# Gate matrices from two fp16 pieces in place of three bf16 pieces

**Trace summary.** How to read it: one execution, slowest core, us unless ns; L and a number is a source line. 1 busy time by engine, 2 the same in 40 slices (tenths; PEclk the granted TensorE clock), 3 DMA queues, 4 the chain that set the end, 5 groups by cost and what they waited for, 6 DMA issues and landing times.

```text
span 1742.5 us, 35738 instructions
## 1 busy us (share of the span) xinstructions
PE 1692.6 (97%) x14079; PEld 1547.7 (89%) x14079; DVE 1233.4 (71%) x3689; ACT 672.8 (39%) x1220; POOL 811.1 (47%) x683
## 2 busy tenths in 40 slices
PE   6999999999999999999999999999999999999996
PEld 2985698899999999999999999998888888888886
DVE  8989833299993999988989870166666666666654
ACT  2323443333334444444444444343333333333334
POOL 1200022345555344444343444477777777777730
PEclk8999999999999999999999999999999999999999
DMA  8555544488998698989988998689999999999981
GB/s 307 141 148 187 135 125 158 158 215 240 243 239 241 205 261 252 251 258 261 266 250 232 265 257 258 216 322 360 395 384 371 364 375 351 375 378 369 371 282 61
DMA packets 307718, 458.61 MB, mean 263 GB/s; under 512 B 27008, under 2 KB 217648, under 8 KB 305504
## 3 DMA queue, kind: packets, MB, share of 16 engines
q1 hardware_dynamic: 273648, 355.86, 65.3%
q0 software_dynamic: 33904, 100.48, 16.1%
HBM read 396.27 MB, written 127.10 MB: 300 GB/s over the span
## 4 chain that ended last, share of the span: by engine, by line
PE 94%; DVE 3%; ACT 2%; issue 1%; POOL 0%; DMA 0%; ACTq 0%; DVEq 0%
PE ps L2041 42%; PE ps L2075 28%; PE ps L1728 8%; PE ps L2014 5%; PE ps L2029 3%; PE ps L1660 1%; PE ps L1927 1%; PE ps L1982 1%; PE ps L1818 1%; PE ps L1869 0%; PE ps L1898 0%; PE ps L1688 0%; PE ps L1803 0%; PE ps L1697 0%; PE ps L1914 0%
## 5 line engine op out<-in xcount | busy, mean ns | idle before, releaser
L2041 PE MATMUL ps<-h,hl 128*128 128x256 f32 (+1 forms) x6144 | 759.5, 284 | 0.0
L2041 PEld LDWEIGHTS ps<-h,hl 128*128 128x128 f32 x6144 | 743.4, 188 | 0.1
L882 ACT ACTIVATE hl<-raw 128x512 fp32r<-128x512 f32 x512 | 322.1, 630 | 661.8 <-PE ps L2041 445.7
L653 POOL TENSOR_TENSOR hl<-raw,hl 128x512 fp32r<-128x512 f32 x260 | 363.9, 1402 | 453.9 <-ACT hl L882 453.6
L2075 PEld LDWEIGHTS ps<-WH,hl 128*128 128x128 f32 x3072 | 474.2, 188 | 40.3 <-issue 38.6
L2075 PE MATMUL ps<-WH,hl 128*128 128x336 f32 x3072 | 488.5, 318 | 1.3 <-ACT actr L915 1.3
L1592 DVE TENSOR_TENSOR hl<-raw,hl 128x512 fp32r<-128x512 f32 x252 | 175.9, 699 | 207.0 <-ACT hl L882 205.7
L1521 DVE TENSOR_SCALAR ohB<-ps,selT,gate_pieces 128x128 bf16<-128x128 bf16 x1008 | 282.5, 336 | 0.0
L661 POOL DMA_INDIRECT gathered_act<-act_spill,act_index x184 | 215.2, 1169 | 62.3 <-issue 55.6
L670 POOL DMA_INDIRECT v_rows_ring<-v_rows,v_row_index x184 | 179.1, 973 | 84.5 <-issue 48.9
L1519 DVE TENSOR_SCALAR ohA<-ps,selT 128x128 bf16<-128x128 bf16 x336 | 93.6, 278 | 34.9 <-PE ps L2029 32.8
(11 more groups left out here) (311 smaller groups left out, 1262.5 us busy)
## 6 DMA issues: line engine op xcount, KB each, us to landing
raw<-in_u SPq DMA_DIRECT2D x128, 512.0 KB, 6.9
v_rows<-in_v SPq DMA_DIRECT2D x128, 512.0 KB, 6.2
raw<-in_v SPq DMA_DIRECT2D x128, 512.0 KB, 7.4
act_spill<-actr SPq DMA_DIRECT2D x128, 260.0 KB, 3.5
raw<-in_w_ada SPq DMA_DIRECT2D x64, 512.0 KB, 3.8
gate_spill<-stage SPq DMA_DIRECT2D x21, 1024.0 KB, 8.1
hring<-act_spill SPq DMA_DIRECT2D x128, 168.0 KB, 5.6
gbp<-gate_spill SPq DMA_DIRECT2D x16, 1344.0 KB, 8.2
```

Source lines behind the costliest of these rows:

```text
L653: pool.tensor_tensor(hl[:, n % 2, 1, c], raw[:, n % NRAW, c], hl[:, n % 2, 0, c].bitcast(F32), ALU.subtract).then_inc(s_wlo, 1)
L882: act.activation(hl[:, n % 2, 0, c], raw[:, n % NRAW, c], ACT.Copy).then_inc(s_whi, 1)
L2041: last = pe.matmul(ps[:, 2 * (m % 2) + h, 0:b - a], hl[:, m % 2, w, q * P:(q + 1) * P], h2[:, r, q, a:b], start=q == 0 and (w, r) == (0, 0 ...
```

**Timings so far.**

- time, median of 3 runs: 1746.84 us (1746.49 to 1746.88)
- time of the profiled execution: 1744.35 us
- span of the profiled execution: 1742.5 us
- TensorE products busy: 1692.6 us, 97% of the span
- VectorE, ScalarE, GpSimd busy: 71%, 39%, 47% of the span
- chain that ended last: TensorE 94%, VectorE 3%, ScalarE 2%, issue 1%
- of the chain: L2041, L2075, L2029: 42%, 28%, 3%
- products of L2029: 1008, from 571.4 to 1055.2 us
- mean granted TensorE clock: 0.991

**Computes.**

```python
idx = jnp.take_along_axis(cand_i, pos, axis=-1)   # i1 * N_KEYS + i2
g = jax.nn.softmax(top_s, axis=-1)
...
ub = jnp.take(u_tab, ib, axis=0)
vb = jnp.take(v_tab, ib, axis=0)
act = jax.nn.gelu(jnp.einsum('tkd,td->tk', ub, xb))
return jnp.einsum('tk,tkd->td', gb * act, vb)
```

**Modification.** The one-hots and their ring become fp16. The gate is multiplied by 32768, and the product is cut into two fp16 pieces in place of three bf16 pieces; a token is then two products in place of three, and VectorE writes two gated one-hots in place of three. ScalarE's copy out of PSUM multiplies by 1/32768. Preparing the pieces is four operations in place of six. The iota that the one-hots are compared with stays in PSUM, read as fp16.

```diff
--- before.py
+++ after.py
@@ -19,7 +19,7 @@
 
 F32 = mybir.dt.float32
 F32R = mybir.dt.float32r
-BF16 = mybir.dt.bfloat16
+HALF = mybir.dt.float16
 U32 = mybir.dt.uint32
 I32 = mybir.dt.int32
 ALU = mybir.AluOpType
@@ -64,7 +64,8 @@
 NGS = ND // GBLK
 GPB = GBLK // 4
 OHR = 12
-NP = 3
+NP = 2
+GSCALE = 32768.0
 GATE0 = 38
 GATE1 = GATE0 + 74
 GCH = 119
@@ -233,7 +234,7 @@
             ga = sb(tk, "gathered_act", [P, NG])
             Wd = sb(tk, "Wd", [P, 2, NGT, 32])
             gp = sb(tk, "gate_pieces", [P, NP, ND])
-            gp16 = sb(tk, "gate_piece_16", [P, ND], BF16)
+            gp16 = sb(tk, "gate_high_half", [P, ND], HALF)
             with ExitStack() as tp:
                 h2 = sb(tp, "h2", [P, 2, KD, T], F32R)
                 with ExitStack() as ts_:
@@ -246,8 +247,8 @@
                     rs = sb(ts_, "rs", [P, 2, NTT * HEADS])
                     expo = sb(ts_, "expo", [P, NTT, NSEL])
                     selv = sb(ts_, "selv", [P, NTT, 3, NSEL])
-                    ohA = sb(ts_, "ohA", [P, OHR, P], BF16)
-                    ohB = sb(ts_, "ohB", [P, OHR, NP, P], BF16)
+                    ohA = sb(ts_, "ohA", [P, OHR, P], HALF)
+                    ohB = sb(ts_, "ohB", [P, OHR, NP, P], HALF)
                     with ExitStack() as e1:
                         cand = sb(e1, "cand", [P, HEADS, NCAND])
                         wk = sb(e1, "wk", [P, 2 * NK])
@@ -275,7 +276,7 @@
                 WH0 = sb(cs, "WH0", [P, 2, JB, ND], F32R)
                 gbp1 = sb(cs, "gbp1", [P, NGS, JB, GBLK])
         WHL = (WH0, WH1)
-        iota16 = ps[:, 7, 0:P // 2].bitcast(BF16)
+        iota_h = ps[:, 7, 0:P // 2].bitcast(HALF)
         GBP = (gbp0, gbp1)
         yo = vring[:, :, :, :].rearrange("p a c d -> p (a c d)")[:, 0:KD * T].rearrange("p (k t) -> p k t", k=KD)
 
@@ -927,7 +928,8 @@
                     act.wait_ge(s_gst[step % 2], 16 * (step // 2))
                 act.wait_ge(s_tok, 4 * (g + 1))
                 act.activation(stage[:, step % 2, :, 4 * i:4 * i + 4].rearrange("p j t -> p t j"),
-                               ps[:, 4 + g % 2, :].rearrange("p (t j) -> p t j", t=4), ACT.Copy).then_inc(s_gev, 1)
+                               ps[:, 4 + g % 2, :].rearrange("p (t j) -> p t j", t=4), ACT.Copy,
+                               scale=1.0 / GSCALE).then_inc(s_gev, 1)
 
             def weighted_hi(j):
                 act.wait_ge(s_w, j + 1)
@@ -1501,12 +1503,10 @@
 
             def gate_pieces():
 
-                left = selT[:, 2, 0:ND]
-                for k_ in range(NP - 1):
-                    link(dve.tensor_copy(gp16[:], left))
-                    link(dve.tensor_copy(gp[:, k_, :], gp16[:]))
-                    tt(gp[:, NP - 1, :], left, gp[:, k_, :], ALU.subtract)
-                    left = gp[:, NP - 1, :]
+                link(dve.tensor_scalar(gp[:, 1, :], selT[:, 2, 0:ND], GSCALE, None, ALU.mult))
+                link(dve.tensor_copy(gp16[:], gp[:, 1, :]))
+                link(dve.tensor_copy(gp[:, 0, :], gp16[:]))
+                tt(gp[:, 1, :], gp[:, 1, :], gp[:, 0, :], ALU.subtract)
 
             gate_pieces()
             made = [0]
@@ -1516,9 +1516,9 @@
                     tok = made[0]
                     after(dve, s_tok, tok - OHR + 1)
                     s = tok % OHR
-                    dve.tensor_scalar(ohA[:, s, :], iota16, selT[:, 0, tok:tok + 1], None, ALU.is_equal)
+                    dve.tensor_scalar(ohA[:, s, :], iota_h, selT[:, 0, tok:tok + 1], None, ALU.is_equal)
                     for k_ in range(NP):
-                        last = dve.tensor_scalar(ohB[:, s, k_, :], iota16, selT[:, 1, tok:tok + 1],
+                        last = dve.tensor_scalar(ohB[:, s, k_, :], iota_h, selT[:, 1, tok:tok + 1],
                                                  gp[:, k_, tok:tok + 1], ALU.is_equal, ALU.mult)
                     last.then_inc(s_oh, 1)
                     made[0] += 1
```

**Estimate beforehand.** The prediction took TensorE to bound the gate-matrix stage: 1746.84 us less 18.2 us for 336 dropped one-hot products and 0.8 us at the first group gave 1727.8 us, range 1725.5 to 1731.5.

**After the run.** The edit saved 1.2% of the run time.

The changed kernel takes 1723.76 us (1723.64 to 1726.57), the kernel before beside it 1746.66 us: a ratio of 0.9877, 95% interval 0.9865 to 0.9889, so 22.9 us faster, with 19.4 to 23.6 us by the interval. Timed a second time it was 1724.71 us against 1747.70 us, ratio 0.9874 (0.9858 to 0.9891).

A forecast was written before the change was run, and what follows sets the result against it.

The forecast's parts named there:

- its sum, 1746.84 - 18.2 - 0.8: Whole kernel: the time before, less 18.2 us for dropped products and 0.8 us at the first group, giving 1727.8 us.
- The term for the wait at the first group: Gate stage, first four tokens: TensorE's 2.9 us wait for VectorE shrinks by about 1 us; the sum takes 0.8.
- the term for the products: One-hot products of the gate stage: 84 groups lose four each, 336 x 54 ns = 18.2 us.
- the range: Forecast for the whole kernel's time: 1725.5 to 1731.5 us around 1727.8 us.
- TensorE sets the pace: Stage building the gate matrices: first products never kept waiting, so time off the one-hot products between them shortens the end.
- fp16 costs the same as bf16: One-hot products: equal width keeps 54 ns each; the rival, weight loads no longer overlapped, about 1794 us (slower: 0.03).
- VectorE drops 113 us of writes: Gated one-hots: 336 writes of 336 ns go, but TensorE waited for VectorE only once, at the first group.
- The base: The kernel before's time, 1746.84 us, from which the forecast subtracts its terms.
- The streams stay ahead: First products already run at full pace between groups, so streams should keep up when the stage is about 18 us shorter.

**Why the prediction was right in its mechanism and 4 us off in its time.**

The main cause of the measured outcome is TensorE's time for the third product of each token. With that product alone put back, and VectorE's work left reduced, the kernel took 1743.19 us (the kernel before beside it 1745.55 us, the changed kernel 1723.76 us in its own timing), and the stretch from the first of the first products to the first of the second products went from 785.8 back to 804.0 us. That is 18.2 us of the 20.6 us by which this stretch had become shorter.

The step of the prediction that failed is its sum, 1746.84 - 18.2 - 0.8. The term for the wait at the first group, 0.8 us, measured 1.9 us, and the term for the products, 18.2 us, measured 18.7 us. With both put right the time would have been 1726.24 us, inside the range. What took it out of the range is a further 2.3 us that no trace places and whose cause stays open; the range, 2.3 us wide on that side, had no room for it.

- *TensorE sets the pace, and a product costs the step between starts, 54 ns, so 336 of them are worth 18.2 us.* The mechanism is right, and the size nearly so. From the first to the last one-hot product the trace of after is 18.7 us shorter (465.1 against 483.8 us), 55.7 ns a product. The 54 ns were a group's 0.65 us divided by twelve; what counts is what a group loses with four of its products, 0.22 us. Putting the product back gave 18.2 us, 54.2 ns a product; that the sum had the same 18.2 is partly chance, since the form that was put back runs 0.5 us faster than the kernel before. TensorE's first products were never kept waiting in the shorter stage either. The Trainium skill, "TensorE: Matmul & The Clock Gate", section "Back-to-back issue gap", gives about 81 ns a product for a stream of weight loads and products of 128 columns, and about 56 ns for an isolated product without the weight load; this case's trace agrees with the second and not the first, with 55.7 ns, each product with a weight load of its own.
- *fp16 costs the same as bf16.* Right: three fp16 pieces in the kernel before gave 1745.92 us against 1745.55 us, ratio 1.0003 (0.9994 to 1.0013), and two bf16 pieces in the changed kernel have the same gate stretch, 785.8 us.
- *VectorE drops 113 us of writes, but that is off the path.* The conclusion is right, the amount was misread: the writes overlap, three of them in 0.84 us at 336 ns each, so a write is worth about 0.25 us, and VectorE's busy time fell by 82 us. With the writes alone put back, the stage grew by 1.1 us.
- *The wait at the first group shrinks by about 1 us.* Here the sum was mis-sized: the step from the first product of the stretch to the first one-hot product is 1.9 us shorter (571.4 - 343.2 = 228.2 before, 571.3 - 345.0 = 226.3 after), and TensorE's recorded wait went from 2.9 to 1.0 us. Twelve writes became eight for these four tokens, which the run with the third write put back prices at 1.1 us; and the preparation of the pieces, which I had called only "a little shorter", went from 2.57 us (564.84 to 567.41) to 1.66 us (566.63 to 568.29) on VectorE, 0.9 us, with four dependent operations where there were six. Both stand one behind the other ahead of the group, so they add up. The 0.9 us are read from the timelines; no run changed the preparation alone.
- *The base, and the range.* With 18.7 and 1.9 us the sum would have been 1746.84 - 20.6 = 1726.24 us. Of the 2.5 us from there to 1723.76, 0.2 are the base: beside the change the kernel before took 1746.66 us. The other 2.3 us have no cause that a trace shows. Two executions of the changed kernel differ by 2.5 us in the stretches ahead of the gate stage and behind it (345.0 and 593.9 us, 343.6 and 592.8 us) and not at all in it, and the kernel before was seen from 1743.93 to 1751.40 us. The range reached 2.3 us below the forecast, and scatter of that size alone takes a time out of it. Against scatter as the whole answer stands that a second timing gave 23.0 us; for it, that three fp16 pieces and two bf16 pieces, which differ as the two kernels do and were timed side by side, lie 20.4 us apart (1745.92 and 1725.53 us). The intervals of both timings of the change (19.4 to 23.6 and 19.0 to 24.8 us) hold 20.6 as well. It stays open.
- *The streams stay ahead.* In the stage, yes. Behind it, the products of gathered rows waited for their DMA for 1.6 and 0.4 us in two executions of the changed kernel, and for 1.4 and 1.5 us in the other two kernels with two products a token; in three kernels with three products it was nothing, 0.6 and 0.8 us. Whether the faster stage gave that back, or it comes and goes with the execution, these few traces do not say.

**What to carry to other kernels.**

On an engine that never idles, an instruction is worth the step between starts: 55.7 ns here where the record of one shows 219. Count instructions and that step, and check the first one of a series on its own, because it waits for the whole chain of preparation, each operation of which adds to it. Past that first group, cutting the writes of an engine that is ahead mostly lengthened its waits (82 us less work became 61 us more waiting for a free place). Two executions of one kernel differed by 2.5 us outside the changed stage and by nothing in it, so a change of 20 us is measured in the stage and not by two spans.

**What the runs showed of the hardware.**

- Each of the 336 products of 128 columns that were dropped, with a weight load of its own and at a granted clock of 1.00, was worth 55.7 ns (18.7 us between the first and the last one-hot product), though a weight load is recorded with 98 ns and a product with 219 ns. fp16 and bf16 agree: 0.43 us for a group of eight in either.
- VectorE's 128x128 gated one-hot writes are recorded with 334 ns (fp16) and 336 ns (bf16), and start 0.25 us apart (three of them in 0.84 us).
- With three products a token, the later groups follow each other a little faster when the third product reads the second piece again: 483.3 us from the first to the last one-hot product (569.8 to 1053.1), against 483.8 us with three different pieces (571.4 to 1055.2). I don't know why.
